# A short recurrence of the gated delta rule, moved for half of its heads from GpSimd to VectorE

### Which function is being tuned?

```python
    sol = lax.linalg.triangular_solve(lhs, jnp.moveaxis(rhs, 3, 2), left_side=True,
                                      lower=True, unit_diagonal=True)
    u, w = sol[..., :dv], sol[..., dv:]
...
    def step(s, inp):
        u_c, w_c, qk_c, qg_c, kd_c, dec_c = inp
        v_new = u_c - jnp.einsum("bhlk,bhkv->bhlv", w_c, s)
        o = jnp.einsum("bhlk,bhkv->bhlv", qg_c, s) + jnp.einsum("bhls,bhsv->bhlv", qk_c, v_new)
        s = s * dec_c[..., None, None] + jnp.einsum("bhlk,bhlv->bhkv", kd_c, v_new)
        return s, o
```

### What was edited?

The recurrence over the 16 columns of the blocks is done for heads 0 to 3 on GpSimd and for heads 4 to 7 on VectorE, in the phase `rep` of each; `expand` waits for both. Both use the same buffers, of which each engine takes its half of the heads. A semaphore `Y_rest_ready` is added to the list of names.

```diff
...
+                if phase == "rep":
+                    heads = slice(4, 8)
+                    rep, Y, tmp = b["rep"][:, :, heads, :], b["Y"][:, :, heads], b["step"][:, :, heads]
+                    link(v.tensor_copy(Y, unit_16.unsqueeze(2).to_broadcast([P, 16, 4])))
+                    for q in range(4):
+                        wait_drained(eng, ("gRep", m, q))
+                    for j in (range(15), range(15, 0, -1))[d]:
+                        left = (slice(j + 1, 16), slice(0, j))[d]
+                        n = left.stop - left.start
+                        link(v.tensor_tensor(tmp[:, 0:n, :], rep[:, left, :, j], Y[:, j:j + 1, :].to_broadcast([P, n, 4]), ALU.mult))
+                        ins = v.tensor_tensor(Y[:, left, :], Y[:, left, :], tmp[:, 0:n, :], ALU.subtract)
+                        if n > 1:
+                            link(ins)
+                    ins.then_inc(s["Y_rest_ready"], 1)
                 if phase == "expand":
                     eng.wait_ge(s["Y_ready"], m + 1)
+                    eng.wait_ge(s["Y_rest_ready"], m + 1)
                     for head in range(GDN_HEADS):
                         ins = v.tensor_tensor(b["XT"][:, head, :].rearrange("p (g j) -> p g j", j=16),
                                               b["Y"][:, :, head].unsqueeze(1).to_broadcast([P, 8, 16]),
@@ -1585,14 +1600,15 @@
                     for h, heads, dims in halves:
                         part = b["A"][:, heads, :]
                         g.tensor_tensor(part, part, by_row((off_below, off_above)[d]), ALU.mult).then_inc(s["off_ready"], 1)
-                    rep, Y, tmp = b["rep"], b["Y"], b["step"]
-                    link(g.tensor_copy(Y, unit_16.unsqueeze(2).to_broadcast([P, 16, GDN_HEADS])))
+                    heads = slice(0, 4)
+                    rep, Y, tmp = b["rep"][:, :, heads, :], b["Y"][:, :, heads], b["step"][:, :, heads]
+                    link(g.tensor_copy(Y, unit_16.unsqueeze(2).to_broadcast([P, 16, 4])))
                     for q in range(4):
                         wait_drained(eng, ("gRep", m, q))
                     for j in (range(15), range(15, 0, -1))[d]:
                         left = (slice(j + 1, 16), slice(0, j))[d]
                         n = left.stop - left.start
-                        link(g.tensor_tensor(tmp[:, 0:n, :], rep[:, left, :, j], Y[:, j:j + 1, :].to_broadcast([P, n, GDN_HEADS]), ALU.mult))
+                        link(g.tensor_tensor(tmp[:, 0:n, :], rep[:, left, :, j], Y[:, j:j + 1, :].to_broadcast([P, n, 4]), ALU.mult))
                         ins = g.tensor_tensor(Y[:, left, :], Y[:, left, :], tmp[:, 0:n, :], ALU.subtract)
                         if n > 1:
                             link(ins)
```

More of the change, by code:

```diff
@@ L416, in two_block_kernel @@
             "gdn_clipped", "gdn_decay", "gdn_decayT", "gdn_masked", "gdn_maskedT", "n_ready",
-            "one_plus_n", "off_ready", "spread_ready", "XT_ready", "Y_ready", "r_ready", "kv_ready", "k_rest_ready", "k_sums", "gate_gain", "k_rooted", "y_ready", "o_normed", "mod_filled", "mod_drained", "rows2_in", "norm_in", "norm_rows_ready", "h_ffn_ready", "beta_cum_ready",
+            "one_plus_n", "off_ready", "spread_ready", "XT_ready", "Y_ready", "Y_rest_ready", "r_ready", "kv_ready", "k_rest_ready", "k_sums", "gate_gain", "k_rooted", "y_ready", "o_normed", "mod_filled", "mod_drained", "rows2_in", "norm_in", "norm_rows_ready", "h_ffn_ready", "beta_cum_ready",
             "gain_in")}
```

### What did one profiled run look like?

One profiled execution on the slowest core, in us unless ns is written; L12 is line 12 of the kernel. 1 busy time (PEld: TensorE's weight loads), 2 busy tenths in 40 slices (PEclk: granted clock), 3 DMA queues, 4 the chain that ended last, 5 costly groups with the idle time before them and its releaser, 6 DMA issues.

```text
span 1782.2 us, 23021 instructions
## 1 busy us (share of the span) xinstructions
PE 1586.6 (89%) x9408; PEld 1074.5 (60%) x9408; DVE 693.8 (39%) x1459; ACT 382.4 (21%) x833; POOL 220.1 (12%) x368
## 2 busy tenths in 40 slices
PE   7999999999878787788998799979888889899996
PEld 3548555447656464355665478845567764688842
DVE  2206212325324233524443457765666760400003
ACT  1001345103311112232332132132333320100000
POOL 2000000020000000123223000000444412300000
PEclk9999999998889888889999999989998889999998
DMA  7444334641898989699999924421530143344440
GB/s 249 142 161 167 113 127 148 263 150 72 339 393 330 396 347 397 261 395 416 376 369 417 380 87 149 143 94 55 210 107 28 45 162 116 141 142 142 150 157 24
DMA packets 124287, 372.54 MB, mean 209 GB/s; under 512 B 10524, under 2 KB 26518, under 8 KB 107414
## 3 DMA queue, kind: packets, MB, share of 16 engines
q1 hardware_dynamic: 118245, 361.12, 54.0%
q0 software_dynamic: 1568, 8.39, 1.2%
q10 hardware_dynamic: 4368, 1.54, 0.4%
HBM read 369.98 MB, written 1.05 MB: 208 GB/s over the span
## 4 chain that ended last, share of the span: by engine, by line
PE 71%; DMA 15%; DVE 8%; ACT 2%; issue 2%; POOL 1%; SPq 0%; DVEq 0%; ACTq 0%; POOLq 0%
PE psum L2003 49%; DMA ring<-in_w_up 7%; PE psum L593 6%; PE psum L1802 5%; DMA ring<-in_w_down 4%; DMA ring<-in_w_in 3%; PE psum L1997 2%; PE psum L617 2%; PE psum L1843 1%; PE psum L1786 1%; PE psum L1824 1%; PE psum L2150 1%; PE psum L2120 1%; DVE area L1253 1%; POOL area L1595 1%
## 5 line engine op out<-in xcount | busy, mean ns | idle before, releaser
L2003 PE MATMUL psum<-ring,area 128*128 128x512 f32 (+1 forms) x1040 | 451.1, 593 | 10.9 <-DMA ring<-in_w_in 2.5
L2003 PE MATMUL psum<-area,ring 128*128 128x256 f32 (+1 forms) x2048 | 450.8, 380 | 9.9 <-DMA ring<-in_w_in 7.5
L2003 PEld LDWEIGHTS psum<-area,ring 128*128 128x128 f32 x2048 | 384.1, 195 | 66.2 <-DMA ring<-in_w_in 12.7
L2003 PEld LDWEIGHTS psum<-ring,area 128*128 128x128 f32 x1040 | 198.5, 193 | 252.4 <-issue 250.5
L593 PE MATMUL psum<-area 128*128 128x128 f32 x1536 | 195.9, 287 | 16.6 <-DVE area L1253 13.4
L593 PEld LDWEIGHTS psum<-area 128*128 128x128 f32 x1536 | 186.6, 201 | 39.2 <-issue 20.2
L1802 PE MATMUL psum<-ring,area 128*32 128x256 f32 x2048 | 137.3, 416 | 43.4 <-DMA ring<-in_w_up 43.4
L2276 ACT ACTIVATE area<-psum 128x512 f32<-128x512 f32 x116 | 66.0, 599 | 469.3 <-PE psum L2003 349.6
L1802 PEld LDWEIGHTS psum<-ring,area 128*32 128x32 f32 x2048 | 70.6, 118 | 97.1 <-issue 68.7
L1997 PE MATMUL psum<-const,area 128*128 128x128 f32 (+1 forms) x544 | 85.4, 284 | 22.5 <-DVE area L1331 5.6
L1997 PEld LDWEIGHTS psum<-const,area 128*128 128x128 f32 (+1 forms) x544 | 66.4, 145 | 56.8 <-issue 24.3
(11 more groups left out here) (314 smaller groups left out, 1393.6 us busy)
## 6 DMA issues: line engine op xcount, KB each, us to landing
ring<-in_w_gate SPq DMA_DIRECT2D x64, 1024.0 KB, 9.3
ring<-in_w_up SPq DMA_DIRECT2D x64, 1024.0 KB, 10.9
ring<-in_w_down SPq DMA_DIRECT2D x64, 1024.0 KB, 12.1
ring<-in_w_in SPq DMA_DIRECT2D x29, 2048.0 KB, 8.4
ring<-in_w_ada SPq DMA_DIRECT2D x12, 2048.0 KB, 8.0
ring<-in_w_in SPq DMA_DIRECT2D x13, 1024.0 KB, 9.7
ring<-in_w_out SPq DMA_DIRECT2D x6, 2048.0 KB, 7.8
ring<-in_w_ffn_gate SPq DMA_DIRECT2D x5, 2048.0 KB, 7.8
```

Of the source, the lines that this page charges most:

```text
L2003: last = nc.tensor.matmul(dst, lhs(k), rhs(k), start=first and k == 0, stop=final and k == count - 1)
```

### How long did it take before?

| what | value |
|---|---|
| median of 3 runs | 1792.08 us |
| the profiled execution: its own time, and the span of its trace | 1783.96 us, 1782.2 us |
| TensorE (PE) busy | 1586.6 us, 89% |
| VectorE (DVE) busy | 693.8 us, 39% |
| GpSimd (POOL) busy | 220.1 us, 12% |
| GpSimd, multiplications of the recurrence (L1595), 120 | 44.6 us, 372 ns each |
| VectorE, `expand` (L1253): its idle time until GpSimd's last subtraction (L1596) | 18.0 us in 4 of 8 steps |
| the transfer engines' busy share from 800 to 830 us (experts and context) | 1.02 |
| the same from 1320 to 1338 us (latent steps) | 0.30 |

### What was predicted before the run?

TensorE was taken to wait for a serial chain of delta-rule steps. Steps 5 and 6 +11.5 us each, step 7 +9, step 4 +2, steps 0 to 3 +6: +40 on 1792 gives 1832; likeliest 1830 us, range 1808 to 1860.

### What happened to the run time?

Run time went up by 1.8%.

The changed kernel took 1821.47 us (median of 4 runs, 1817.61 to 1827.2) against 1789.61 us for the kernel before in the same comparison. The ratio is 1.0176, with a 95% interval of 1.0134 to 1.0217: slower by about 31.5 us by the ratio (the medians differ by 31.9). The interval leaves out 1, so the kernel is slower; it spans 1.02, so whether it is slower by 2% stays open.

A forecast was written before the change was run, and what follows sets the result against it.

The forecast's parts named there:

- a quicker recurrence frees nothing in step 5: Step 5: VectorE's own x, v, cross and out end as GpSimd's recurrence does (1338.8 and 1338.7 us), so nothing is gained.
- a saving of 2 to 3 us: Steps 0, 4 and 7 expand as soon as GpSimd is done; half the width may save 2 to 3 us each.
- `x` and all behind it move by about 9 us: VectorE's added operations stand ahead of x, so x, v, cross, out and the next expansion move by about 9 us.
- 11.5 each: Steps 5 and 6 were each forecast to lose 11.5 us.
- The chain had been taken as 10 us: VectorE's added chain of some 31 linked operations, stretched beside GpSimd's, was taken as 10 us.
- the two engines disturb each other: GpSimd and VectorE disturb each other on SBUF operands, so two chains in lockstep stretch; VectorE's taken as 10 us.
- an estimate of 7.5 undisturbed: VectorE's 31 linked operations of 4 to 64 elements with their gaps come to about 7.5 us.
- Step 7, +9 forecast: Step 7 was forecast to lose 9 us.
- Step 4, +2 forecast: Step 4 was forecast to lose 2 us, as its gating work moves behind the recurrence.
- Steps 0 to 3, +6 forecast: Steps 0 to 3: experts' VectorE work queues behind the recurrence, transfers 90% busy absorb most; +6 us together.
- The forecast way to a time that isn't slower: Undisturbed chains, VectorE's 6 us, TensorE's other work filling the wait, steps 0, 4, 7 gaining 3 us each: 1785 us.

The follow-up runs named there:

- GpSimd's half alone: The changed kernel with VectorE's recurrence of heads 4 to 7 left out, GpSimd's half for heads 0 to 3 kept: 1785.11 us, ratio 0.9966 against the kernel before.

### Why the prediction came out right, and which of its terms were mis-sized

The prediction said 1830 us in a range of 1808 to 1860, rounded from a sum of +40 us on 1792; measured were 1821.47 us and about +31.5. The delta rule has 8 steps: 0 to 3 run among the experts, 4 to 7 (the latent steps) by themselves. The main cause of the outcome: VectorE's half of the recurrence is a chain of 30 dependent operations, put into an in-order program ahead of the additions of `x`, and TensorE, which in the latent steps runs out of other products, waits for those additions. Without VectorE's part (the recurrence of heads 4 to 7 left out) the kernel took 1785.11 us, ratio 0.9966; with it TensorE waited 7.7 us in each of steps 5, 6 and 7 for `x`, and the latent steps together ran 24.1 us later. The mechanism was the forecast one. The sum was nearer than its terms: steps 5 to 7 were forecast too dear by 3.4, 1.6 and 5.6 us, and TensorE's slower clock, which cost 1.6 to 2.6 us behind each wait for `x`, had no term at all. That the one made up for part of the other is luck.

- **That a quicker recurrence frees nothing in step 5.** It held for the start of the expansion, and missed a gain. VectorE's own work ended as late as GpSimd's recurrence did, so the expansion couldn't start earlier. But with GpSimd's half alone step 5 still gained 1.5 us and step 6 0.8. GpSimd's next multiplications now came ahead of the expansion, which took 2.39 us instead of 3.90; in step 5 TensorE's wait for it was 0.73 us shorter, and the 48 products behind the wait took 7.05 us instead of 7.85. Where a saving of 2 to 3 us had been named, step 4 gained 1.0 us and step 7 3.0; all four latent steps gained 6.3.
- **That `x` and all behind it move by about 9 us, or by more where the chain is stretched.** It held: `x` started 8.5 us behind the end of the copies instead of 1.2 us ahead of it, 9.6 us later. Step 5 lost 8.1 us and step 6 9.9, where 11.5 each had been forecast. The mis-sized terms in step 5 are these. The chain had been taken as 10 us, and 8.4 were measured. TensorE's product that needs `x` had come 1.8 us behind the end of `x`'s first addition (1326.93 against 1325.14 in the kernel before), so 9.6 us of delay made a wait of 7.7. The slower clock, which had no term, added 1.8, and the shorter expansion gave 1.5 back.
- **That the two engines disturb each other.** It held, in a smaller size than taken. VectorE's chain took 8.41 us beside GpSimd's and 6.96 us with GpSimd's recurrence left out, against an estimate of 7.5 undisturbed; a 128x52 operation took 0.34 us against 0.24. GpSimd's chain was hardly longer for it: 10.06 us, against 9.87 in the context steps and 10.37 in step 5 with VectorE's part left out. With GpSimd's recurrence left out the latent steps ran 16.4 us later instead of 24.1. The 7.7 us are 2.7 in step 4, where VectorE's chain fell from 9.87 to 7.71 us, 1.1 in step 5, 3.0 in step 6 and 0.9 in step 7. The Trainium skill, page "SBUF — State Buffer", section "SBUF: two separate sides", says that where a VectorE operation with two SBUF inputs meets a GpSimd operation that reads SBUF, whichever starts first has their shared port pair for the whole instruction and the other one fully blocks. The trace agrees in the order and differs in the length. In step 5 of the kernel after, a 128x52 operation of VectorE starts 0.03 us behind one of GpSimd's of 0.30 us and ends 0.07 us behind its end; waiting for the whole of it and then running for its own 0.24 us would have made 0.51 us, and it took 0.34. So a short operation pays less than the whole wait, and the two chains run in lockstep at GpSimd's pace (a start every 0.38 us, against 0.37 with VectorE's part left out) until the operations get small.
- **Step 7, +9 forecast, +3.4 measured.** This is the worst-sized term. The wait for `x` came in full, 7.7 us, and with the slow products behind it step 7 was 9.4 us later. Then 6.0 us came back at the expansion. In the kernel before, VectorE's expansion waited 1.90 us for GpSimd and ran for 3.90 us, at first beside GpSimd's next multiplications. In the kernel after it starts right behind VectorE's own work and takes 2.44 us. TensorE's wait for it shrank from 5.87 to 2.41 us, and the 48 products behind the shorter wait ran at the full clock (1.00 against 0.66): 5.5 us instead of 8.0. Of these gifts the sum can have held only the named 2 to 3 us for a quicker recurrence (11.5 less 2.5 is 9); the shorter expansion and the clock had been left out.
- **Step 4, +2 forecast, +2.7 measured.** The gating work queued behind the recurrence, as said: TensorE waited 11.4 us for it instead of 9.3. The slower clock behind the longer wait made the other 0.7.
- **Steps 0 to 3, +6 forecast with the waits absorbed by transfers.** With the work split in these steps only the kernel took 1797.46 us, ratio 1.0046 (1.0021 to 1.0071), +8 us. Most was absorbed: TensorE's 15.2 us of new waits for `x` stood against 15.8 us less of its waits for weights. What stayed was mostly the clock: over the 300 us around these steps TensorE lost 10.8 us in the profiled execution, 4.1 by more idle time and 6.7 by longer products at a granted clock of 0.92 instead of 0.95.
- **What the sum left out.** After each wait for `x` TensorE ran at half its clock for a while. In the stretch behind the wait of step 5 the granted clock was 0.52 of full speed, near its lower level of 1.2 GHz, and 16 products took 3.69 us where 48 had taken 5.52 before. This adds about 1.8 us to the 7.7; the shorter expansion takes 1.5 back, and 8.1 is what step 5 lost. In step 6 the slow products cost more, 2.6 us behind the wait and 1.3 ahead of it (the granted clock was 0.70 there against 1.00), which is why step 6 lost 9.9.

Stretches of step 5 in the kernel after (us, busy time of PE, PEld, DVE, ACT, POOL, then granted clock, DMA share, GB/s):

```profile
1335.00:1339.30 4.30, 4.30 (x34) 3.73 (x32) 1.21 (x5) 2.05 (x4) 1.07 (x4) 1.00 0.00 0
1339.30:1347.00 7.70, 0.01 (x1) 0.00 (x0) 6.84 (x28) 0.00 (x0) 5.91 (x23) 0.78 0.00 0
1347.00:1350.60 3.60, 3.58 (x17) 3.59 (x18) 2.45 (x4) 0.00 (x0) 0.81 (x4) 0.52 0.00 0
```

The expansion of step 7, in the kernel before and then in the kernel after, with the products that wait for it and the stretch of these products, with the same columns as above.

```profile
1430.66 3.90 DVE L1253 TENSOR_TENSOR area<-area,const 128x128 f32<-128x128 f32 x8 [1.90 <-POOL area L1596]
...
1434.62 8.17 PE L593 MATMUL psum<-area 128*128 128x128 f32 x48 [5.87 <-DVE area L1253]
...
1434.60:1442.60 8.00, 7.98 (x48) 7.99 (x49) 4.45 (x9) 2.93 (x5) 0.00 (x0) 0.66 0.01 2
```

```profile
1468.31 2.44 DVE L1268 TENSOR_TENSOR area<-area,const 128x128 f32<-128x128 f32 x8
...
1470.81 5.62 PE L593 MATMUL psum<-area 128*128 128x128 f32 x48 [2.41 <-DVE area L1268]
...
1470.80:1476.30 5.50, 5.49 (x49) 5.50 (x50) 4.44 (x9) 2.92 (x5) 0.00 (x0) 1.00 0.01 3
```

Two things might have been taken for the cause and aren't, or are only its smaller part. The volume given to VectorE: with one head there instead of four (a quarter of the elements, as many operations) the kernel still took 1809.31 us, ratio 1.0112, and VectorE's chain 7.15 us instead of 8.41. And the place in the program alone: with VectorE's half moved from ahead of `x` to behind `v` the kernel took 1814.16 us, ratio 1.0141, because VectorE also masks, adds and expands in what is left of the step. Whether the rounds woven one by one between VectorE's other operations would do better wasn't tried.

The forecast way to a time that isn't slower needed the chain at 6 us and TensorE's other work to fill the wait. The chain alone took 6.96 us, and in the latent steps there wasn't enough such work: with the split in steps 4 to 7 only the kernel took 1812.13 us, ratio 1.0137.

### What carries over to other kernels?

Before half of a serial recurrence goes to a second engine, count its dependent operations, not its elements, and read in the timeline what that engine's next instruction is and who waits for it: thirty small operations took 7.15 us for one head and 8.41 for four. An engine that is 39% busy over the kernel can be on the chain in just the stretch where it gets the work. If the first engine's chain ends together with the second engine's own work, as here in step 5, the split has little to win (1.5 us in step 5 with GpSimd's half alone) and all of its length to lose. And read what stands behind a wait as well: a gap of 5.87 us slowed the next 48 products from 5.5 to 8.0 us, and a gap of 2.41 us didn't.

### What did the runs show of the hardware that was not expected?

Most of a short VectorE operation is a fixed part: 0.16 us at 128x4 and 0.22 us at 128x60 (the subtraction of two SBUF operands, GpSimd idle). The Trainium skill, page "VectorE: DVE Perf Modes", section on the trn2 errata, gives (N + 151) / 0.96 ns for an fp32 addition of two tensors, measured at 512 and 2048 elements. Carried down to 4 and 60 elements, as an estimate, this is 161 and 220 ns; the trace agrees. The multiplications of the same chain took a little longer, 0.25 us at 128x60.

Beside a long GpSimd operation, a short VectorE one grows by far more than its own length. Step 4 of the kernel after, in the timeline:

```profile
1296.51 2.03 POOL L1591 TENSOR_TENSOR area<-area 128x512 f32<-128x512 f32 x2
1296.52 1.05 DVE L1260 TENSOR_TENSOR area<-area 128x8 f32<-128x8 f32 x1
1297.60 0.96 DVE L1259 TENSOR_TENSOR area<-area 128x4 f32<-128x4 f32 x1
1298.59 0.16 DVE L1260 TENSOR_TENSOR area<-area 128x4 f32<-128x4 f32 x1
```

Two operations that elsewhere take 0.17 and 0.16 us took 1.05 and 0.96 beside GpSimd's two multiplications of 128x512, each nearly as long as one of these. The first ends at 1297.57, about as GpSimd's first multiplication does (half of 2.03 us behind 1296.51). In the kernel before it had also been the other way round: in step 4 a GpSimd operation of about 0.4 us took 1.26 beside a VectorE one of 1.30, and the whole recurrence took 15.3 us there against 12.9 in step 5. With one head on VectorE a 128x15 subtraction took 0.32 us beside a GpSimd operation of 0.45, and ended 0.05 us behind it.

The slower clock stands behind shorter waits as well: with GpSimd's recurrence left out TensorE waited 6.26 us, and the 16 products behind it took 3.78 us.
